# A hybrid encoder step on eight cores: the first stage's opening and tail, four banks for the query projections, and a reordered second-layer block

## The diff under test

First stage: only tile 0 is loaded ahead of the weight pieces; tile 1 follows the first five pieces and tile 2 the rest, with the tables. PE projects tile 0 before it transposes tile 1, waiting for each row block of the weight by itself. At the end the transposes of the last tile's keys come after the index query's projection.

Stage 3: `rA` has banks 0, 1, 4 and 5.

Second layer's block: the scores keep only `QSS` and two pieces of VectorE's beside them; `QF`, `DEC 0`, `QHI`, `QLO`, `QT` follow `SIGNS`; `RVC`, `U` and `ST` come one quarter later after their projection, `ag` and `rq` later in the list, `REBASE` right behind round 14. There are 77 atoms for 73, since fewer quarters stand among the scores. The search ends with atom 49, and pieces 30 to 43 come after the selection.

```diff
-                        for i in range(1 if layer and n_all > 1 else 0, min(2, n_all)):
-                            hidden_in(i)
-                        first = share(0)[:5]
-                        for n in first:
+                        hidden_in(0)
+                        for n in share(0)[:5]:
+                            load_piece(sp, n)
+                        if n_all > 1:
+                            hidden_in(1)
+                        for n in share(0)[5:]:
                             load_piece(sp, n)
...
-                        for i in range(1 if layer else min(2, n_all)):
-                            square(i)
+                        square(0)
...
-                                if layer and i == 0 and n_all > 1:
+                                if i == 0 and n_all > 1:
                                     normed(1)
...
-                            if layer and i == 0 and n_all > 1:
+                            if i == 0 and layer == 0:
+                                for k in range(KT):
+                                    pe.wait_ge(S("wlo"), k + 1)
+                                    last = projection(layer, b, tiles[i], 0, P, (k,))
...
+                            if i == 0 and n_all > 1:
                                 hidden(1)
...
-                        for i in range(max(n_all - LAG, 0), n_all):
+                        for i in range(max(n_all - LAG, 0), n_all - 1):
                             keys(i)
...
                         projection(layer, b, searched[0], 1, P).then_inc(b.filled, 1)
+                        keys(n_all - 1)
...
-                order += [("IQ",), ("PJ", "rk0", 0), ("PJ", "rk0", 1), ("IQT",), ("IQC",), ("QSQ",), ("QSS",)]
-                first = [("rk0", 2), ("rk0", 3)] + [("rv0", q) for q in range(4)] + [("rk1", 0), ("rk1", 1)]
-                beside = {1: [("QF",)], 2: [("QHI",), ("DEC", 0)], 3: [("QLO",)], 4: [("QT",)], 5: [("QTC",), ("RVC", 0)]}
+                order += [("IQ",), ("PJ", "rk0", 0), ("PJ", "rk0", 1), ("IQT",), ("IQC",), ("QSQ",)]
+                beside = {1: [("PJ", "rk0", 2)], 2: [("QSS",)], 3: [("PJ", "rk0", 3)], 5: [("PJ", "rv0", 0)], 7: [("PJ", "rv0", 1)]}
                 for h in range(IH):
-                    order += [("REL", h), ("PJ", *first[h])] + beside.get(h, [])
-                    pieces_to(h)
-                order += [("EDGE",), ("RANKS",), ("SIGNS",)]
+                    order += [("REL", h)] + beside.get(h, [])
+                    pieces_to(h // 2 + 1)
+                order += [("EDGE",), ("RANKS",), ("SIGNS",), ("QF",), ("DEC", 0)]
...
-                        atoms[-1].append(("RVC", i))
+                        after(1, ("RVC", i))
...
-                SEARCHED, CHOSEN = len(atoms) * 50 // 73, len(atoms) * 58 // 73
+                KEPT, EARLY = 3, 30
+
+                SEARCHED, CHOSEN = len(atoms) * 47 // 73, len(atoms) * 58 // 73
...
-                        if used_atoms <= CHOSEN:
-                            pieces_to(IH + (ready_at[9] - IH) * used_atoms // CHOSEN)
+                        if used_atoms <= SEARCHED:
+                            pieces_to(IH // 2 + (EARLY - IH // 2) * used_atoms // SEARCHED)
+                        elif CHOSEN < used_atoms <= OWN_DONE:
+                            pieces_to(EARLY + (ready_at[9] - EARLY) * (used_atoms - CHOSEN) // (OWN_DONE - CHOSEN))
...
-            rA, rT, _ = rings()
+            _, rT, _ = rings()
+            rA = Ring([bank[j] for j in (0, 1, 4, 5)], [ring_sems[j] for j in (0, 1, 4, 5)])
```

More of the change, by code:

```diff
@@ L513, in _ @@
                                 load_tables(sp)
-                            for n in share(i):
-                                if n not in first:
-                                    load_piece(sp, n)
+                            for n in share(i) if i else ():
+                                load_piece(sp, n)
                             if 2 <= i <= n_all + 1:
@@ L651, in _ @@
                         for i in range(n_all + LAG + 1):
-                            if i + 1 < n_all and (i or not layer):
+                            if i and i + 1 < n_all:
                                 normed(i + 1)
@@ L744, in _ @@
                                 pe.wait_ge(use["T", i, j].freed, use["T", i, j].n + 1)
-                            if i == 0 and layer == 0:
-                                pe.wait_ge(S("wlo"), KT)
                             if b.n:
                                 pe.wait_ge(b.freed, b.n)
-                            projection(layer, b, tiles[i], 0, P).then_inc(b.filled, 1)
-                            if layer and i == 0 and n_all > 1:
+                            if i == 0 and layer == 0:
+                                for k in range(KT):
+                                    pe.wait_ge(S("wlo"), k + 1)
+                                    last = projection(layer, b, tiles[i], 0, P, (k,))
+                            else:
+                                last = projection(layer, b, tiles[i], 0, P)
+                            last.then_inc(b.filled, 1)
+                            if i == 0 and n_all > 1:
                                 hidden(1)
@@ L1277, in atom @@
                     atoms.append(list(steps) + following.pop(len(atoms), []))
-                following[0] = [("U", 0)]
-                following[1] = [("ST", 0)]
+                following[0] = [("QHI",)]
+                following[1] = [("QLO",)]
+                following[3] = [("QT",)]
+                following[4] = [("QTC",)]
                 for name in names:
-                    for q in range(2 if name == "rk1" else 0, 4):
+                    for q in range(2 if name == "rv0" else 0, 4):
                         atom(("PJ", name, q))
@@ L2296, in project_ahead @@
                             pe.wait_ge(S("wlo"), KT * (loads[2].index(c) + 1))
-                        w = [use[turn] for n, turn in enumerate(STAGE3) if n % 2 == j][-1]
+                        w = [use[turn] for n, turn in enumerate(STAGE3) if n % 4 == j][-1]
                         pe.wait_ge(w.freed, w.n + 1)
```

20 lines of the change are left out of this document (9 added, 11 removed).

## What the kernel has to compute

```
u = rms_norm(h, norm_g) @ w_in
(a_q, a_k, a_v, a_gate, i_q, i_k, i_w, r_q, r_k, r_v, r_gate) = split_cols(u)
q = rms_norm(a_q by head, q_norm_g);  k = rms_norm(a_k by head, k_norm_g);  v = a_v
score = sum over 8 index heads of relu(i_q @ i_k.T * IDX_SCALE) * i_w     # admissible keys only
idx = top_k(score, min(256, L // 4))
attn = softmax(q @ k[idx].T * ATTN_SCALE) @ v[idx]                        # chunk-causal
ret, r_new = retention(r_q, r_k, r_v, state, pos)                         # rotary, decay, per token causal
h = h + concat(attn * silu(a_gate), rms_norm(ret) * silu(r_gate)) @ w_out
h = h + sigmoid(rms_norm(h, ple_norm_g) @ ple_gate) * (p @ ple_proj)
```

## Baseline

| | |
|---|---|
| median of 3 runs | 1067.87 us (1067.45 to 1067.91) |
| profiled execution, its own time | 1066.86 us |
| its span on core 0 | 1065.1 us |
| PE busy / DVE / ACT / POOL | 88% / 69% / 51% / 39% |
| granted TensorE clock, core 0 | 0.966 |
| second-layer block | 859 to 1065 us |

### Profiler output for the unedited kernel

How to read it: one execution, slowest core, us unless ns; L and a number is a source line. 1 busy time by engine, 2 the same in 40 slices (tenths; PEclk the granted TensorE clock), 3 DMA queues, 4 the chain that set the end, 5 groups by cost and what they waited for, 6 DMA issues and landing times. The chain is left out here.

```text
span 1065.1 us, 16375 instructions; the slowest of 8 cores (34.1 to 1065.1 us)
## 1 busy us (share of the span) xinstructions
PE 935.5 (88%) x5844; PEld 519.7 (49%) x5844; DVE 732.4 (69%) x1478; ACT 547.9 (51%) x1039; POOL 418.5 (39%) x573
## 2 busy tenths in 40 slices
PE   4869986999999999968999989997999879997975
PEld 3534432444455555544666655543555534443542
DVE  3765877676988887846998886524565757668642
ACT  4735754984133334326667675414334446693641
POOL 1850002531344444333333332102433546888380
PEclk9989998999999999976999999999999999998999
DMA  6522102441000001005333332117343222322120
GB/s 217 166 63 89 60 11 87 141 139 59 12 21 11 20 11 60 1 10 161 103 105 129 125 125 89 61 40 238 135 141 102 72 81 89 129 99 99 59 82 23
DMA packets 52824, 92.27 MB, mean 87 GB/s; under 512 B 8448, under 2 KB 18176, under 8 KB 52736
## 3 DMA queue, kind: packets, MB, share of 16 engines
q1 hardware_dynamic: 52320, 91.06, 26.3%
q10 hardware_dynamic: 416, 0.09, 0.0%
HBM read 74.35 MB, written 16.78 MB: 86 GB/s over the span
## 5 line engine op out<-in xcount | busy, mean ns | idle before, releaser
L381 PE MATMUL PS<-W,H 128*128 128x512 f16 (+1 forms) x2304 | 511.0, 378 | 16.9 <-DVE U L2271 9.4
L381 PEld LDWEIGHTS PS<-W,H 128*128 128x128 f16 x2304 | 224.2, 99 | 260.0 <-DVE U L2271 11.3
L1766 PE MATMUL PS<-W,H 128*128 128x512 f16 x552 | 126.6, 385 | 5.7 <-DVE H L400 3.8
L353 ACT ACTIVATE W<-U,cols 128x512 f16<-128x512 f32 (+1 forms) x168 | 114.2, 708 | 17.3 <-DMA U<-w_chunks 12.7
L367 POOL TENSOR_SCALAR U<-U,cols 128x512 f32<-128x512 f32 (+1 forms) x84 | 74.1, 883 | 116.0 <-ACT W L353 114.4
L369 POOL TENSOR_TENSOR W<-U,W 128x512 f16<-128x512 f32 x88 | 110.4, 1255 | 7.4
L1156 DVE TENSOR_SCALAR_CACHE_REDUCE KIT<-SC,cand,rank 128x384 bf16<-128x384 f32 (+1 forms) x124 | 107.8, 869 | 3.1
L1766 PEld LDWEIGHTS PS<-W,H 128*128 128x128 f16 x552 | 54.1, 99 | 70.3 <-issue 6.6
L360 DVE SCALAR_TENSOR_TENSOR W<-U,cols,W 128x512 f16<-128x512 f32 (+1 forms) x88 | 78.0, 904 | 8.1 <-ACT W L353 7.4
L2979 ACT ACTIVATE U<-PS 128x512 f16<-128x512 f32 (+3 forms) x96 | 46.1, 488 | 53.4 <-PE PS L3147 53.4
L3100 DVE SCALAR_TENSOR_TENSOR U<-PS,U 128x512 f16<-128x512 f32 (+3 forms) x96 | 52.7, 552 | 28.6 <-ACT U L2979 28.2
(11 more groups left out here) (288 smaller groups left out, 1489.3 us busy)
## 6 DMA issues: line engine op xcount, KB each, us to landing
U<-w_chunks SPq DMA_DIRECT2D x176, 256.0 KB, 3.2
U<-x_prompt SPq DMA_DIRECT2D x16, 512.0 KB, 4.3
p_spill<-U SPq DMA_DIRECT2D x8, 512.0 KB, 5.0
h_spill<-U SPq DMA_DIRECT2D x8, 512.0 KB, 2.9
U<-h_spill SPq DMA_DIRECT2D x8, 512.0 KB, 4.8
KIT<-p_spill SPq DMA_DIRECT2D x8, 512.0 KB, 5.7
U<-w_kvi SPq DMA_DIRECT2D x16, 164.0 KB, 4.1
q_spill<-U SPq DMA_DIRECT2D x8, 256.0 KB, 3.3
```

The source lines that it names most:

```text
L353: nc.scalar.activation(hi, stage, ACT.Copy, scale=gain).then_inc(S("whi"), 1)
L381: last = nc.tensor.matmul(b.ap[0:r, 0:w], H16[:, x, k, here], slot[:, y, k, 0:w], start=k == 0 and x + y == 0, stop=k == KT - 1 and x == 1)
L1766: last = nc.tensor.matmul(b.ap, H16[:, x, k, here], slot[:, y, k, :], start=starts and k == ks[0] and x + y == 0, stop=stops and k == ks[- ...
```

## Forecast, written ahead of the run

It took VectorE and ScalarE's scores, search and selection to bound the block, PE waiting 7.75 us. Terms +0.8 - 2.8 - 2.4 + 1.5 = -2.9 us from 1067.87 gave 1065.0 us; 8-in-10 range 1057.5 to 1070.5.

## Timing with the edit

Change in run time: -0.29%.

The changed kernel takes 1064.87 us (median of 23 runs) against 1067.45 us for the kernel before, timed beside it (23 runs). The ratio is 0.9971, with a 95% interval of 0.9957 to 0.9985: 3.1 us faster (1.6 to 4.6). The middle of that lies beyond the 0.2% (2.1 us) that can be told from no change, its near end does not. The profiled execution spans 1062.7 us on core 0; before, 1065.1.

What follows compares the result with a forecast made beforehand.

Steps and rivals of the forecast that it cites:

- the forecast's own: Main case for the whole kernel: 1065.0 us, own range 1062.5 to 1067, chance 0.45.
- the opening: First stage, start: tile 0's keys copied at 25.9 us against 24.9, a loss of 0.8 us.
- the block: Second layer's block as a whole: 1.5 us longer, between 5 shorter and 7 longer.
- tail: End of the first stage: 3.7 us gained, 0.9 given back to the clock, net 2.8 us.
- banks: Stage 3 with four banks: last transposes released by VectorE's last low half, a gain of 2.4 us.
- Scores and search: Second layer's block: search 8 us earlier (4 to 9), first logits 2.4 us earlier, the 7.75 us wait gone.
- The new stall: Third transposes at T + 19.9 us, T being the first logits; PE idle 8 to 9 us behind late pieces.
- Behind the stall: After the third transposes: one extra quarter shows 0.8 us, six more pieces on ScalarE show 2.0 us (0 to 4.3).
- the second cold start: PE's low-clock restart at the third transposes: said to replace one before, so nothing added; 1.8 us counted at `rk1`.
- That the pieces arrive in time: Rival in the second layer's block: 7.75 us kept, block 6 to 8 shorter, 1057 to 1059 us; chance 0.20.
- ScalarE as the pace: Rival in heads 2 to 5: ScalarE paces attention, idle below about 2 us, 1070 to 1072 us; chance 0.17.
- The rule on VectorE's and GpSimd's reads: Scores: two-input VectorE instructions and GpSimd's SBUF reads block each other; by it the scores end at about 879 us.

Runs made afterwards that it cites:

- e1_opening: The kernel before with only the new opening of the first stage: 1065.75 us against 1068.05 us, ratio 0.9985.
- e11_one_wait: The kernel before with the new opening's order, but the first projection waiting for all its pieces at once: 1065.69 us against 1067.92 us, ratio 0.9976.
- e2_tail: The kernel before with only the last keys' transposes moved behind the index projection: 1064.55 us against 1068.05 us, ratio 0.9997.
- e8_six_more: The changed kernel with six more pieces (30 to 35) prepared during the selection: 1055.42 us against 1066.56 us for the kernel before, ratio 0.9889.
- e10_ten_more: The changed kernel with ten more pieces (30 to 39) prepared during the selection: 1061.66 us against 1067.92 us for the kernel before, ratio 0.9935.
- e4_block: The kernel before with only the reordered block of the second layer: 1072.59 us against 1068.05 us, ratio 1.0030.

## Afterwards

### Why the prediction held, and where it did not

- **The whole.** Predicted 1065.0, measured 1064.87, and the case that came true is the forecast's own. That it lies within 0.2 us is luck, for it is closer than its steps: the opening had the wrong sign, the block was 1.7 too optimistic (+3.2 for +1.5), tail and banks overlap by 0.6 to 1.4, and the untouched middle stretch varies by more than any of these. Ahead of stage 4 it said -4.4 and the profile has -4.2, against the very execution from which the steps were worked out.
- **Opening: wrong, sign and size.** The step had the product start at 16.9 (16.3) and end at 23.1 (22.5), so PE's part was nearly right. The copy of tile 0's keys was put at 25.9 and came at 25.02, level with the 24.97 of the old trace. What failed besides is the comparison: I took 24.9 of one execution as the old copy of the keys, and in other executions of the old opening the product ends at 25.5 to 27.1. The change lets three pieces land earlier; at the stage's end that is 1.0 us in the mean, while the times of `e1_opening` and `e11_one_wait` have 2.9 and 2.4. Where the rest arises was not found. The step also took the product's length from a restart at low clock, and the view has the granted clock at 1.00 there. That the waits by row block give nothing was right (`e11_one_wait`).
- **Tail: right.** 3.7 gross in both, 0.6 given back for 0.9 in `e2_tail`.
- **Banks: right alone** (2.3 for 2.4, and the last transposes at VectorE's low half), but only 1.3 to 2.1 beside the tail. The sum added the two.
- **Scores and search: right in the main.** From the block's start the sign change is at 23.5 us for 31.7, 8.2 earlier, and the search is done at 96.0 (94 predicted); the query's product on VectorE ends at 24.9 (24.5 predicted); the wait at `rk1` is 4.93, above the 3 to 4. The first logits come 1.8 earlier, for 2.4, and the 7.75 us go.
- **The new stall: right, link by link.** Third transposes at T + 19.7 for T + 19.9, with idle time of 9.22 for 8 to 9, ScalarE waiting for the last piece of the input embedding, GpSimd behind `DEC 7`.
- **Behind the stall: the term that was mis-sized.** I gave 0.8 to the extra quarter and 2.0 to six pieces on ScalarE, nothing to the clock. From the third transposes to the end it was 77.1 for 73.0, 4.1 more. The longer part is the way to the last tile's update of the state (`U 7`, behind a wait of 2.8 to 3.0 us in these four). Windows over it, the columns as above, before, the change, `e8_six_more` and `e10_ten_more`:

```profile
992.08:1021.33 29.25, 24.83 (x283) 18.07 (x283) 19.18 (x35) 22.42 (x40) 17.67 (x20) 1.00 0.27 91
985.63:1020.75 35.12, 29.58 (x288) 21.45 (x289) 21.69 (x38) 26.32 (x46) 23.51 (x26) 0.87 0.44 136
973.56:1009.12 35.56, 28.60 (x288) 19.95 (x289) 21.30 (x37) 25.18 (x44) 23.02 (x27) 0.90 0.41 134
983.18:1017.40 34.22, 27.26 (x289) 19.43 (x289) 19.70 (x36) 23.74 (x42) 18.78 (x22) 0.95 0.37 109
```

In the change this way is 5.9 us longer, and behind it 1.8 come back. PE is busy 4.75 us longer for five matmuls more on record (the extra quarter has six, 1.3 us), at a clock of 0.87 for 1.00; the rest is idle time. The windows further up give the loss to the clock as (1 - 0.55) x 6.4 + (1 - 0.83) x 10 = 4.6 us behind the third transposes, where before nothing was lost until 1020. I had reasoned that the second cold start replaces one before. It does, but the old one ran ahead of the third transposes and was paid by then (it is inside the 133.1), the new one behind them; and a second, behind the 2.52 us wait, is new. The Trainium skill (TensorE: Matmul & The Clock Gate, HAM oscillation) warns that a burst after a long wait starts slow and pays each time, and these rows agree (0.55 behind the wait of 9.22 us). The 2.0 for the pieces was in part there: on the chain of work that ended last ScalarE's high halves hold 2.54 us of this way (998.51 to 999.73 and 1017.48 to 1018.80), 1.70 before. `e8_six_more` took the first of the two cold starts away:

```profile
973.00:980.00 7.00, 6.25 (x70) 4.30 (x71) 5.74 (x11) 4.54 (x8) 4.75 (x5) 1.00 0.47 152
990.00:1000.00 10.00, 7.82 (x61) 4.95 (x62) 4.23 (x8) 7.57 (x14) 7.51 (x9) 0.66 0.43 133
```

Full clock from 973 on; but behind its own wait of 3.18 us at 992.18, the counterpart of the 2.52, it is 0.66, and from the third transposes to the end it has 78.8 us. So the first cold start hung on the stall, as a run shows. That it made the end longer is not shown: `e8_six_more` and `e10_ten_more` do not have it and take 35.6 and 34.2 us for the same way, since PE idles 6.96 us there for 4.42 before and 5.54 in the change. What all spreads in the new order have and the old order has not is the wait behind the last keys' transposes (2.5 to 3.2 us) with the slow clock behind it, and none of the twelve took it away. Why those last 76 to 80 us are longer than the 72 to 74 of the old order stays open beyond that.
- **Rivals.** That the pieces arrive in time did not happen by itself, but `e8_six_more` made it so and gave what it priced: 7.3 us of block for 6 to 8. ScalarE as the pace was not seen (6.67 us idle, against the 2 that it asked for), though its pieces have 0.8 us more of the chain. The rule on VectorE's and GpSimd's reads (the Trainium skill, SBUF — State Buffer, Who interferes with whom), by which the scores' sums would have been done 0.7 us sooner than I put them, isn't told apart: they were done at 21.1 us from the block's start, for 20.7 by my step and 20 by the rule. Four of them beside GpSimd's root and piece took 5.61 us together, and the last, with GpSimd idle, 1.27. A piece's low half on VectorE took 1.64 beside one on GpSimd (from 870.77) and 0.74 otherwise, which agrees with the rule; the sums do not decide it.

### What to carry to other kernels

A queue of work that is cut to fit one engine's free time also sets when the next loads may be issued: move late pieces only as far as the piece that frees their buffer does not fall behind something on another engine. Try the number of pieces on both sides: here 30, 31, 36, 40 and 44 by the end of the selection gave 209.2 to 210.6, 210.6, 201.9, 206.5 and 209.6 us of block (the last at a clock of 0.943). Before a step that starts with DMAs is priced, look at more than one execution of it.

### What was not expected of the hardware

The same opening differs from one execution to the next by 2.8 us (the product's start at 19.25 to 22.02) when two tiles of hidden states (512 KB each) are queued ahead of the pieces, and by 1.0 when one is. PE's granted clock in the 6.4 us behind a wait of 9.22 us was 0.55, and 0.66 in a window of 10 us around one of only 3.18. A stretch of unchanged code of nearly 600 us varies by 6.7 us between kernels and executions at an ordinary clock (591.1 to 597.8; without `e4_block` 591.1 to 595.2), more than most of the parts that were measured here.
